# Four stage boundaries redrawn: the experts' sum, the latent norms, the turning of u, and the gates of the long convolution

**Trace summary.** How to read it: one execution, slowest core, us unless ns; L and a number is a source line. 1 busy time by engine, 2 the same in 40 slices (tenths; PEclk the granted TensorE clock), 3 DMA queues, 4 the chain that set the end, 5 groups by cost and what they waited for, 6 DMA issues and landing times. The chain is left out here.

```text
span 3282.5 us, 34715 instructions
## 1 busy us (share of the span) xinstructions
PE 3004.3 (92%) x13879; PEld 1796.3 (55%) x13879; DVE 1045.8 (32%) x2190; ACT 744.4 (23%) x1670; POOL 155.7 (5%) x256
## 2 busy tenths in 40 slices
PE   6999997999999589899999999999997685998999
PEld 3447755555454275567645666555554243464674
DVE  3441442322222120125331047333310873201242
ACT  2111551000000021234330148420001110312442
POOL 0000000011011000000000002001110001000000
PEclk9999997999999889999999999999998897999999
DMA  6665445999999811120101220012223224022200
GB/s 224 231 231 192 155 161 158 382 385 391 388 389 387 318 37 52 39 77 1 39 0 52 65 78 2 14 64 89 89 90 131 82 71 147 0 58 55 74 1 32
DMA packets 242839, 445.59 MB, mean 136 GB/s; under 512 B 26799, under 2 KB 108927, under 8 KB 239356
## 3 DMA queue, kind: packets, MB, share of 16 engines
q1 hardware_dynamic: 230678, 407.15, 35.3%
q0 software_dynamic: 9488, 22.11, 1.9%
q10 hardware_dynamic: 2518, 14.16, 1.0%
HBM read 413.20 MB, written 37.78 MB: 137 GB/s over the span
## 5 line engine op out<-in xcount | busy, mean ns | idle before, releaser
L361 PE MATMUL hyena_in_main<-hT,weight_slots 128*128 128x256 f32 (+1 forms) x1024 | 332.9, 488 | 5.0 <-PEq L1240 5.0
L361 PEld LDWEIGHTS hyena_in_main<-hT,weight_slots 128*128 128x128 f32 x1024 | 195.4, 191 | 141.7 <-issue 128.6
L2496 PE MATMUL moe_ph<-expert_weights,moe_x_T 128*64 128x256 f32 x2048 | 241.2, 389 | 15.4 <-DMA expert_weights<-w 7.4
L2496 PEld LDWEIGHTS moe_ph<-expert_weights,moe_x_T 128*64 128x64 f32 x2048 | 147.1, 140 | 124.6 <-issue 44.1
L361 PE MATMUL swa_in_main<-hT,weight_slots 128*128 128x512 f32 (+1 forms) x576 | 190.6, 491 | 5.0 <-PEq L1240 5.0
L1263 PE MATMUL post_y<-expert_weights,hT 128*128 128x512 f32 x384 | 168.1, 597 | 21.2 <-PEq L3339 20.0
L1460 PE MATMUL qkv_main<-hT,weight_slots 128*128 128x512 f32 (+1 forms) x384 | 167.8, 580 | 0.9 <-PEq L1017 0.9
L361 PE MATMUL mla_down_main<-hT,weight_slots 128*128 128x512 f32 (+1 forms) x448 | 159.3, 516 | 0.9 <-DVE expert_weights L461 0.9
L361 PEld LDWEIGHTS swa_in_main<-hT,weight_slots 128*128 128x128 f32 x576 | 110.3, 192 | 84.8 <-issue 77.7
L361 PE MATMUL mla_up_main<-expert_weights,weight_slots 128*128 128x512 f32 (+1 forms) x416 | 146.5, 511 | 2.8 <-PEq L1017 2.4
L1263 PE MATMUL post_y<-expert_weights 128*128 128x512 f32 x320 | 138.5, 593 | 1.6 <-PEq L799 1.6
(11 more groups left out here) (407 smaller groups left out, 4069.0 us busy)
## 6 DMA issues: line engine op xcount, KB each, us to landing
expert_weights<-w SPq DMA_DIRECT2D x96, 2048.0 KB, 21.4
first_w_out<-w_mod SPq DMA_DIRECT2D x12, 2048.0 KB, 8.3
expert_weights<-w_mod SPq DMA_DIRECT2D x12, 2048.0 KB
weight_slots<-w_in SPq DMA_DIRECT2D x16, 1024.0 KB
weight_slots<-c_w_in SPq DMA_DIRECT2D x16, 1024.0 KB
weight_slots<-a_w_in SPq DMA_DIRECT2D x14, 1024.0 KB
expert_weights<-scr_spectra SPq DMA_DIRECT2D x12, 1024.0 KB, 4.8
weight_slots<-b_w_in SPq DMA_DIRECT2D x10, 1024.0 KB
```

The costliest lines, as they stand in the source:

```text
L361: mm = pe.matmul(main[u][0:unit.rows, 0:unit.cols], lhsT, rhs, start=(c == 0), stop=(c == r.kc - 1))
L2496: mm = pe.matmul(bank[half * T:(half + 1) * T, 0:HF], x_T[:, c, :], w[:, c, half * HF:(half + 1) * HF], start=(c == 0), stop=(c == KD - 1))
```

**Old kernel.**

| | before |
|---|---|
| median of 3 runs | 3281.36 us |
| profiled execution, its own time | 3284.2 us |
| its span | 3282.5 us |
| TensorE matmuls busy | 3004.3 us (92%) |
| VectorE busy | 1045.8 us (32%) |
| ScalarE busy | 744.4 us (23%) |
| GpSimd busy | 155.7 us (5%) |
| mean granted TensorE clock | 0.96 of full |

**Task.**

```python
def hierarchical_moe(h, ...):              # first block, last step: x = x + this
    ...                                    # two experts a token
        a = jax.nn.silu(xb @ w1[e]) * (xb @ w3[e])
        return a @ w2[e]
    ...
    y = jnp.zeros((n + 1, d), h.dtype).at[row_tok].add(yb * row_gate[:, None].astype(h.dtype))

def mla_mixer(hx, hc, w_in, g_q, w_q, g_kv, w_kv, w_out, with_ctx_out):
    cq_x, ckv_x, kr_x, gate_x = jnp.split(hx @ w_in, split_at, axis=-1)     # 512, 256, 64, 1024 columns
    ...
        q = (rmsnorm(cq, g_q) @ w_q).reshape(...)
        kv = (rmsnorm(ckv, g_kv) @ w_kv).reshape(...)
    ...
    y_x = (o_x.reshape(b, n, A_WIDTH) * jax.nn.silu(gate_x)) @ w_out

def hyena_mixer(hx, hc, ...):
    def run(h):
        p = h @ w_in
        u = short_conv(p[..., :(C_ORDER + 1) * C_WIDTH], conv_w, conv_b)
        gate = p[..., (C_ORDER + 1) * C_WIDTH:]
        v, *gx = jnp.split(u, C_ORDER + 1, axis=-1)
        z = v
        for o in range(C_ORDER):
            z = gx[o] * bidir_long_conv(z, filt[:, 0, o], filt[:, 1, o], filt_bias[o])
        return (z * jax.nn.silu(gate)) @ w_out

def second_block(...):
    for layer in range(4):
        hx = rmsnorm(x, g_pre[layer]) * (1.0 + scale_x) + shift_x            # hc from ctx alike
        ...                                                                  # the layer's mixer
        x = x + gate_x * rmsnorm(yx, g_post[layer])
```

**Change tried.** It does four things.

1. The stage for the rest of the blocks, the sum and layer 0's norm become one stage. It waits for the experts' stores and for the small tiles where they are used; the ctx tiles are normed while the rows come in, two of the four x tiles while later ones are added, and the last two (`LEFT_TILES`) at the start of layer 0's projection, which now takes the ctx tiles first. Its first weights are loaded behind the rows.
2. The latents' norm runs inside the down projection: squares during the narrow third range, scaling in place after it, and the turning between the units of the gate columns, two blocks behind each unit, through two PSUM banks.
3. u's rows are all read back, 16 loads of 384 KB, while the projection computes the gate columns, and are turned at the end of that stage through two pairs of PSUM banks instead of four.
4. In the convolution GpSimd multiplies factor and gate ahead into one factor, through four buffers, and VectorE writes the end result; the loads wait for VectorE's reading instead of GpSimd's product.

```diff
+def load_ahead(sp, w, r, in_use=None):

     Stage.loaded_ahead = min(2, r.groups)
     for g in range(Stage.loaded_ahead):
+        if in_use is not None:
+            sp.wait_ge(*in_use[g])
         load_group(sp, w, g, r, g)
...
+                def ended(i):
+                    if tokens_first is not None and i == 0:
+                        tokens_first.load(sp, [(s_stored[u], 16 * tokens_first.n // 2 + stored0[u])
+                                               for u in range(len(ranges[0].units))])
+                each(sp, body, ended)
                 if ahead is not None:
-                    for s in range(2):
-                        sp.wait_ge(s_last[s], rounds[s])
...
+                        if opens(r, g) and 0 <= u - turn_at < len(last_tiles):
+                            normed.turn_on_tensor(pe, u - turn_at)
+                        if beside_latent(r, g):
+                            latent.turn_on_tensor(pe, g * len(r.units) + u)
...
+                if tokens_first is not None:
+                    tokens_first.on_tensor(pe)
...
+                        if beside_latent(r, g):
+                            latent.copy_on_scalar(act, nc.scalar, g * len(r.units) + u)
...
+                def ended(i):
+                    if latent is not None and i == 1:
+                        latent.squares_on_scalar(act, nc.scalar)
+                    elif latent is not None and i == 2:
+                        latent.norm_on_scalar(act, nc.scalar)
+                each(act, body, ended)
+                if tokens_first is not None:
+                    tokens_first.copies(act, 0, lambda out, src: nc.scalar.activation(out, src, ACT.Copy))
...
+class LatentNorm:
...
+        self.blocks = [(q, c, first, n) for q, part in enumerate(parts)
+                       for first, n in ((0, XT), (XT, part.tiles - XT)) if n for c in range(part.width // P)]
...
+    def squares_on_scalar(self, act, scalar):
+
+        self.rows_written(act)
+        for k in range(0, len(self.tiles), 2):
+            if k:
+                act.wait_ge(self.s_sq[0], k // 2)
+            scalar.activation(self.squares[0][:, 0:self.parts[self.tiles[k][0]].width], self.rows_of(k), ACT.Square,
+                              accum_out=self.sums[:, k:k + 1]).then_inc(self.s_sq[0], 1)
...
+    def norm_on_scalar(self, act, scalar):
+
+        act.wait_ge(self.s_mean, len(self.parts))
+        scalar.activation(self.root[:], self.sums[:], ACT.Sqrt, bias=self.consts["eps"][:]).then_inc(self.s_root, 1)
+        act.wait_ge(self.s_inv, 1)
+        for k in range(0, len(self.tiles), 2):
+            x = self.rows_of(k)
+            scalar.activation(x, x, ACT.Copy, scale=self.inv[:, k:k + 1]).then_inc(self.s_normed[0], 1)
...
+    def turn_on_tensor(self, pe, i):
+
+        for m in range(2 * i, min(2 * i + 2, len(self.blocks))):
+            q, c, first, n = self.blocks[m]
+            if m == 0:
+                for e in range(2):
+                    pe.wait_ge(self.s_normed[e], (len(self.tiles) + 1 - e) // 2)
+            pe.wait_ge(self.s_copied[m % 2], m // 2)
+            for t in range(n):
+                mm = pe.transpose(self.banks[m % 2][:, t * P:(t + 1) * P],
+                                  self.parts[q].x[:, first + t, c * P:(c + 1) * P], self.consts["identity"][:])
+            mm.then_inc(self.s_turned, 1)
...
+            eng.wait_ge(self.s_turned, m + 1)
+            copy(part.out_T[:, c, at:at + n * P], self.banks[e][:, 0:n * P], part.scale(c)).then_inc(self.s_copied[e], 1)
...
+LEFT_TILES = 2
...
                 filters.finish(sp)
                 for tile, src in tiles:
-                    sp.dma_start(tile, src).then_inc(s_tiles, 16)
-                load_ahead(sp, consts["weights"], following)
-                sp.wait_ge(s_tiles, 16 * len(tiles))
+                    sp.dma_start(tile, src).then_inc(Stage.tiles_in, 16)
...
-                for s in range(2):
-                    pool.wait_ge(s_x[s], 16 * E // 2 + x0[s])
-                    pool.wait_ge(s_stored[s], 16 * E // 2 + stored0[s])
...
+def rest_and_combine(nc, experts, routed, slot_info, results, consts, x_rows, passes, post_gates, following, ahead, n_tiles):
...
+        normed = TileNorm(st, following[:-LEFT_TILES], [st.psum(f"turned{b}", [P, BANK]) for b in range(2)], consts)
...
                 where_used(nc.sync, program)
+                passes_stored(sp)
+                for k in range(XT):
+                    for j in range(2):
+                        sp.dma_start(rows_of[2 * k + j], of_token[j, k]).then_inc(s_rows[2 * k + j], 16)
+                load_ahead(sp, consts["weights"], ahead)
+                gated.store(sp)
+                sp.wait_ge(Stage.tiles_in, 16 * n_tiles)
...
                 where_used(nc.tensor, program)
+                gated.on_tensor(pe)
+                for k in range(len(normed.tiles)):
+                    normed.turn_on_tensor(pe, k)
...
                 where_used(nc.scalar, program)
+                act.wait_ge(Stage.tiles_in, 16 * n_tiles)
+                for k in range(len(normed.tiles)):
+                    if k >= CT:
+                        act.wait_ge(s_added, 2 * (k - CT) + 2)
+                    normed.root_on_scalar(act, nc.scalar, k)
+                    normed.norm_on_scalar(act, nc.scalar, k)
+                    if k >= CT - 1:
+                        for m in range(CT) if k == CT - 1 else [k - 1] if k > CT else []:
+                            normed.copy_on_scalar(act, nc.scalar, m)
+                normed.copy_on_scalar(act, nc.scalar, len(normed.tiles) - 1)
...
                 where_used(nc.vector, program)
+                dve.wait_ge(Stage.tiles_in, 16 * n_tiles)
+                gated.on_vector(dve, nc.vector)
+                for k in range(CT):
+                    normed.norm_on_vector(dve, nc.vector, k)
+                for k in range(CT):
+                    normed.copy_on_vector(dve, nc.vector, k)
+                for k in range(XT):
+                    for j in range(2):
+
+                        dve.wait_ge(s_rows[2 * k + j], 16)
+                        if j:
+                            dve.wait_ge(s_added, 2 * k + 1)
+                        nc.vector.scalar_tensor_tensor(x_rows[:, k, :], rows_of[2 * k + j], routed.gates[:, j, k:k + 1],
+                                                       x_rows[:, k, :], ALU.mult, ALU.add).then_inc(s_added, 1)
+                    if 1 <= k <= XT - LEFT_TILES:
+                        normed.norm_on_vector(dve, nc.vector, CT + k - 1)
+                    if 2 <= k <= XT - LEFT_TILES + 1:
+                        normed.copy_on_vector(dve, nc.vector, CT + k - 2)
...
-        experts_stage(nc, experts, routed, results, consts, tiles, following, filters)
-    rest_stage(nc, experts, routed, a["slot_info"], results, consts)
-    combine_experts(nc, experts, x, results, routed.gates, post_gates)
+        passes = experts_stage(nc, experts, routed, results, consts, tiles, filters)
+    rest_and_combine(nc, experts, routed, a["slot_info"], results, consts, x, passes, post_gates, next_tiles,
+                     following, len(tiles))
...
+        latent = LatentNorm([Normed(cq, len(q_tiles), A_QR, cq_T, 0, lambda c: g_q[:, c:c + 1]),
+                             Normed(ckv, XT + CT, A_KVR, ckv_T, 0, lambda c: g_kv[:, c:c + 1])],
+                            qn.rearrange("p c n -> p (c n)"))
...
-            Range(A_QR // GROUP, columns(w_in, 0, KD), kept_tokens(cq, q_tiles), hT, KD),
...
+            Range(A_QR // GROUP, columns(w_in, 0, KD), kept_tokens(cq, in_order[:len(q_tiles)]), hT, KD),
...
-            consts, ahead=Range(A_WIDTH // GROUP, up_q, [], None, q_c), last_tile=last_tile)
...
-        norm_and_turn(nc, f"{name}_norm", parts(cq, cq_T, g_q, A_QR, with_ctx) + parts(ckv, ckv_T, g_kv, A_KVR, True),
-                      consts, scratch=qn.rearrange("p c n -> p (c n)"))
+            consts, ahead=Range(A_WIDTH // GROUP, up_q, [], None, q_c), last_tiles=last_tiles, latent=latent)
...
+class TokensFirst:
...
+    def load(self, sp, stored):
+
+        for s, count in stored:
+            sp.wait_ge(s, count)
+        for k in range(self.n):
+            sp.dma_start(self.places[k], self.u[k * P:(k + 1) * P, :]).then_inc(self.s_in, 16)
+
+    def on_tensor(self, pe):
+
+        pe.wait_ge(self.s_in, 16 * self.n)
+        for k in range(self.n):
+            if k >= 2:
+                pe.wait_ge(self.s_out[k % 2], k // 2)
+            for tok, at, nb in SEGS.values():
+                for parity in range(2):
+                    for c in range(nb):
+                        first = tok + parity + 2 * P * c
+                        to = at + parity * nb + c
+                        mm = pe.transpose(self.bank[k % 2][:, to * P:(to + 1) * P],
+                                          self.places[k][:, first:first + 2 * P - 1:2], self.consts["identity"][:])
+            mm.then_inc(self.s_turned, 1)
+
+    def copies(self, eng, which, copy):
+
```

(176 more changed lines are left out.)

142 lines of the change are left out of this document (46 added, 96 removed).

**Predicted.** The prediction took TensorE to set the time, idling at stage boundaries. Gains of 16 (experts' end) + 10 (latents) + 14 (u) + 18 (convolution) = 58 us gave 3223 us, range 3208 to 3240.

**Effect.** New time over old: 0.9816, so faster.

The changed kernel took 3220.39 us (median of 4 runs, 3218.66 to 3221.93) against 3281.0 us: a ratio of 0.9816, 95% interval [0.9804, 0.9829], 60.6 us less. The forecast was 3223 us. Its span is 3220.2 us, 62.3 us under the span before.

A forecast was written before the change was run, and what follows sets the result against it.

The forecast's parts named there:

- Latents, 10 us forecast: Latents' norm in the down projection: idle time replaced by some waiting for ScalarE, turning kept; 5 us a layer, 10 for two.
- u, 14 us forecast: Hyena projection's end to convolution, 34.6 us: DMA wait of 11.5 us goes, transposes and copies stay at some 20; 14 gained.
- The feared stall of the gate columns: Projection before the convolution: u's 6.3 MB queue ahead of the gate columns' weights and stall it by about 30 us.
- The slower outcome that was feared: Whole kernel: u's loads and ScalarE's norms hold up projections and eat the gain, 3290 us; slower by over 0.2%, chance 0.03.
- its own two stalls: Projections: about 30 us from u's 6.3 MB ahead of the gate columns' weights, 15 us a layer from ScalarE's norms.
- Convolution, 18 us forecast: Convolution's end: loading four ahead takes both VectorE waits off the path, output weights issued earlier; 18 us gained.
- The factors' half: Convolution: VectorE's 11.9 us wait for the last factors, queued behind the output weights' load, leaves the path.
- The spectrum's half: Convolution: the 7.6 us wait for a spectrum, held back by GpSimd's products, leaves the path.
- Experts' end, 16 us forecast: Experts' last product to layer 0: gap of 50.5 us becomes about 31, about 3 us of turning comes back; 16 gained.

**Why the prediction was right, and which of its terms were not.**

The time fell by 60.6 us because TensorE lost idle time at four stage boundaries, none of which accounts for most of it. Putting one part back at a time cost 20.3 us for the latents' norm, 18.2 for the turning of u, 10.1 for the convolution's gates and 9.2 for the experts' end, 57.8 us together, and some 61 if each is reckoned against the kernel before as timed in the same rounds (3280.1 us). So the parts add, and none had been taking back what another gave. The forecast of 3223 us came within 3 us of 3220.4, but its four terms were 10, 14, 18 and 16: two were too small by 10 and 4 us, two too large by 8 and 7, and the errors cancelled. That TensorE's idle time at the boundaries sets the time was right; that the sum came so close was luck.

**Latents, 10 us forecast, 20.3 measured.** Before, TensorE stood idle for 9.2 us while the latents were normed and then turned them in 5.9 (8.4 and 5.4 in the last layer). With the norm inside the down projection the prediction counted a gain of 5 us a layer: it kept all of the turning and left some 4 us of waiting for ScalarE beside the projection's narrow third range. No such wait appeared. ScalarE's timeline after the change, in layer 0:

```profile
1228.45 0.42 ACT L1290 ACTIVATE expert_weights<-mla_kn 128x256 f32<-128x256 f32 x1
...
1231.48 0.60 ACT L416 ACTIVATE mla_down_work<-mla_down_main 128x512 f32<-128x512 f32 x1 [2.51 <-PE mla_down_main L378]
...
1236.66 3.14 ACT L1319 ACTIVATE mla_kn<-mla_kn,mla_down_latent_inv 128x512 f32<-128x512 f32 x6 [0.29 <-DVE mla_down_latent_inv L1324]
```

ScalarE ends its squares at 1229.0 and then waits 2.5 us for TensorE, not the other way; the scaling ends at 1239.8, before the first turning at 1243.2. The turning between the gate columns' products delays them by 3.9 us in all (steps of 0.88 us for eight tiles and 0.43 for four), and the next stage's start costs 1.65 us where it cost 1.2. Before, 9.2 + 5.9 + 1.2 = 16.3 us; now 5.6; the difference of 10.7 is what the stretch from the narrow range to the up projection lost in this layer (110.9 to 100.2 us).

**u, 14 us forecast, 18.2 measured.** The prediction read u's rows back during the gate columns, so that the turning would not wait for them. The mechanism was right: with the rows in place TensorE does not wait for DMA, and two pairs of banks hold it up by only 0.2 to 0.3 us a step. Turning and copies were priced at about 20 us and took 17.1. The feared stall of the gate columns behind u's 6.3 MB did not come; their products show no idle time. (The slower outcome that was feared, 3290 us, is 7 above what its own two stalls add up to: 3223 + 30 + 2 × 15 = 3283.)

**Convolution, 18 us forecast, 10.1 measured.** The prediction took two waits of VectorE off the path: 11.9 us for the last factors, which queued behind the output weights' load, and 7.6 us for a spectrum, held back by GpSimd's products. GpSimd's and the DMA queue's timelines before the change show both:

```profile
2722.31 1.54 POOL L3507 TENSOR_TENSOR hT<-hT,weight_slots 128x256 f32<-128x256 f32 x1 [0.53 <-DVE hT L3486]
...
2724.73 0.43 SPq L3346 DMA_DIRECT2D expert_weights<-scr_spectra  x1
...
2752.28 0.43 SPq L211 DMA_DIRECT2D expert_weights<-c_w_out  x1
2752.76 0.58 SPq L3353 DMA_DIRECT2D weight_slots<-scr_u  x1
```

The factors' half came out: that wait went, and the output weights were asked for 200.4 us after the convolution's first product instead of 209.5 (with the old convolution put back). The spectrum's half failed. Before, its request did follow GpSimd's last product of the preceding transform, which ended at 2723.85. But without that tie VectorE's wait is 7.8 us, against 7.6: the queue's program now asked for the spectrum behind its waits for the bank reads of the preceding transform and behind eight loads of factors, at 2678.2, and VectorE, which does those reads just before it needs the spectrum, was ready at 2677.9. With only that request moved ahead the wait disappeared and the kernel took 3215.9 us. Nor did the early request for the output weights free the end: TensorE's idle time before the output projection fell from 20.0 to 14.2 us (20.4 with the old convolution put back), and those 14.2 are the wait for the weights' load, 4 MB that landed 15.3 us after the request; loads asked for 4 to 5 us behind it moved beside it (369 GB/s in all).

**Experts' end, 16 us forecast, 9.2 measured.** The prediction put TensorE's gap between the experts' last product and layer 0 at 31 us, without a sum for it, and the work that comes back at 3. The gap was 36.7 us. With the norms of four tiles left out of the joined stage it was 31.8, so 31 us is about what the stage takes without them. What it missed is the chain: adding, squaring, scaling, turning and copying a tile follow each other on three engines beyond the last transfer, from about 1151 to 1157 us. Behind the gap come 1.8 us of turning, as thought, and 3.1 us that were not: the granted clock was 0.50 from 1140 to 1160 us and 0.80 from 1157.5 to 1172.6, so the first 32 products took 10.1 us instead of 7.0. Before, 48 turnings stood right ahead of the projection and the clock was 1.00 from its start. Two stretches after the change, then the projection's start before it (TensorE's busy time follows the length; the granted clock is the third figure from the end):

```profile
1140.00:1160.00 20.00, 8.37 (x30) 6.81 (x31) 15.88 (x27) 11.69 (x27) 0.00 (x0) 0.50 0.52 184
1157.48:1172.60 15.12, 15.12 (x64) 12.96 (x65) 2.89 (x9) 6.21 (x14) 0.00 (x0) 0.80 0.01 2
...
1171.00:1190.00 19.00, 18.26 (x85) 16.12 (x86) 0.27 (x1) 1.92 (x5) 0.00 (x0) 1.00 0.00 0
```

In the Trainium skill, *TensorE: Matmul & The Clock Gate*, "What's actually happening", an idle array runs at 1.2 GHz and a busy one at 2.4. The granted clock of 0.50 ahead of these products, the lower level, agrees, though TensorE was not wholly idle there: it was busy 8.4 of the 20 us.

**What to carry to other kernels.**

A stage that only norms or turns what the last stage made can go inside it wherever another range of products follows: here 15.1 us of idle time and turning became 3.9 in layer 0. When a wait for a transfer is priced, read where in the queue's program the request stands and what that program waits for just before: here more buffers alone left the request where VectorE still waited 7.8 us for it. A chain through three engines behind the last transfer needs a term of its own (4.9 us here), and so do the first products after a stretch in which TensorE mostly waited (3.1 us here).

**What the runs showed of the hardware.**

In these runs VectorE and GpSimd slow each other when both work on two tensors in SBUF. With the spectrum asked for early, VectorE's 128x1024 operations took 2.28 us beside GpSimd's and 1.22 alone, and three of GpSimd's took 6.47 us where they took 3.88 while VectorE waited. The same happens at the convolution's start in the changed kernel, where two of VectorE's operations took 1.75 and 2.28 us beside GpSimd's and TensorE's first wait rose from 14.1 to 15.7 us; with the old convolution put back it was 14.1 again. The Trainium skill, *SBUF — State Buffer*, "Who interferes with whom", says that a VectorE instruction with two SBUF inputs contends with a GpSimd instruction that reads SBUF; these rows agree.

TensorE reached its first instruction of the joined stage at 1135.4 us, 4 us after VectorE and ScalarE had begun theirs, with nothing in the profile for it to wait on, and VectorE waited 4.2 us for that one turning. The joined stage lets TensorE skip the unused blocks' program first. With the experts' end put back, where that skip has a stage of its own, the same turning began 0.35 us after VectorE's first instruction (1138.66 against 1138.31 us). That points to the skip, but the skip alone was not tried.
